# Moving the vector that the expert dots read from PSUM to SBUF, and giving its two banks to the working pool

## Chip, cores and metric

One core of a Trainium2 chip runs the whole program. The metric is device time of one execution in microseconds. The engines are TensorE (PE, with its weight loads as PEld), VectorE (DVE), ScalarE (ACT), GpSimd (POOL) and SyncE (SP). PSUM has eight banks of 128 x 512 float32; SBUF holds everything else on the chip.

## The reference

Two decoder layers on 512 tokens of width 1024, float32. Each layer is a token mixer (gated DeltaNet, a short convolution and differential attention side by side) and then a PEER layer, which is where the change lies:

```python
def peer_ffn(x, w_q, sub_keys, u_tab, v_tab):
    ...
    q = (xf @ w_q).reshape(t, PEER_HEADS, 2, PEER_DKEY // 2)
    scores = jnp.einsum('thpd,hpnd->thpn', q, sub_keys)
    s_top, i_top = lax.top_k(scores, PEER_TOPK)
    ...
    best, pos = lax.top_k(cand, PEER_TOPK)
    expert_idx = jnp.take_along_axis(cand_idx, pos, axis=-1)
    gates = jax.nn.softmax(best, axis=-1)
    ...
        hid = jax.nn.gelu(jnp.einsum('td,thkd->thk', x_blk, u_tab[idx_blk]))
        coef = g_blk * hid
        return jnp.einsum('thk,thkd->td', coef, v_tab[idx_blk])
```

Each token picks 8 heads x 16 = 128 of 16384 experts. For each of them it takes the dot of its normed activation with a row of the U table, and adds a row of the V table times the resulting coefficient. Both rows have 1024 floats.

## The kernel before

**Tiles.** The 512 tokens are 4 tiles of 128, one token per partition; with 2 layers that makes 8 steps, `solo`, `solo`, then three pairs `lead` and `follow`, in which the lead projects for both. A step t computes the mixer and the expert selection of its tile (`stage_a`) and at the same time works off the experts that step t-1 selected. A last step without a mixer does that alone. All engines meet at the end of a step.

**Gathers.** POOL issues one indirect DMA per expert number and token tile (L405): it reads a column of 128 indices from `idxU` or `idxR` in SBUF and brings 128 rows of 4 KB, 512 KB in all, into one of 16 slots of `ring`. Per step there are 128 U gathers and 128 V gathers, 2048 in the program. POOL waits until a slot has been used (`slot_free`) and issues in a fixed order.

**The dots.** For each U row set, DVE waits for the slot (`row_in`), and one instruction multiplies the slot by `n2U`, the normed activations of the tile of the step before, and sums over the 1024 columns (`dot`, L1015, 1024 times; an accumulator read of 82 ns follows each). It frees the slot for POOL. `n2U` is a PSUM tensor of two banks; at the end of a step DVE copies `n2A` (SBUF) to it (L1341).

**The value rows.** ACT builds small weight blocks (L467), and PE multiplies four V slots per unit into `accs`, two PSUM banks (L748).

**The order.** `PLAN` is written by hand: for each kind of step it says at which named point of `stage_a` how many units come, U for a dot, V for four value rows, C, G, S, H, L for the small operations between. Each engine walks through the same list in order, so a unit whose rows are late holds up what is behind it on its engine.

**The working banks.** The other four banks, `work0` to `work3`, rotate over a fixed list of names: `BANK[name] = (i % BANKS, i // BANKS + 1)`. PE waits in `fill` (L710) until the name `BANKS` places back has been emptied, and in `out_of` (L719) for data that ACT or DVE has taken out of a bank. A level m of the DeltaNet inversion has the names X_m, D_m, DT_m; the projections are pj0 to pj7 (and pk0 to pk7 for the second tile of a pair); qT_i and sc_i belong to the selection. ACT clears the semaphores of the other set during the wq products, those of the banks among them.

**The prologue.** It builds constants, transposes the keys through `work0` to `work3`, parks a quarter of them in `n2A`, and transposes the convolution weights into `accs`.

Of the kernel before, what the change touches and what calls it, by code (L numbers as in the profile page):

```python
# [19 lines left out]
P = 128  # L20
D = 1024
# [7 lines left out]
TAPS = 4  # L29
SC_TAPS = 3  # L30
# [22 lines left out]
PG, P_CW, P_SW, P_ON, P_QG, P_SUB, P_NA, P_DT, P_LAM, P_OFF = 0, 2048, 2096, 2102, 2230, 2294, 2358, 2362, 2366, 2367  # L53
# [57 lines left out]
QUARTER = P // UNIT  # L111
WBUFS = 4
AHEAD = 2
BANKS = 4

TAIL_PRODUCTS = {**{f"op{b}": 16 + 2 * b for b in range(2)}, **{f"wq{b}": 20 + 2 * b for b in range(4)}}
PRODUCTS = {"solo": {**{f"pj{b}": 2 * b for b in range(8)}, **TAIL_PRODUCTS}, "lead": {**{f"pk{b}": 2 * b for b in range(8)}, **TAIL_PRODUCTS},
# [4 lines left out]
for _mode, (_a, _b) in PROJ.items():  # L122
    _g = _a + ["xT0", "xT1", "xT2"] + _b + MIXERS
    BANK[_mode] = {n: (i % BANKS, i // BANKS + 1) for i, n in enumerate(_g)}
    FULL[_mode] = {n: sum(i % BANKS == k % BANKS and m not in PRODUCTS[_mode] for k, m in enumerate(_g[:i + 1])) for i, n in enumerate(_g)}


def build(nc, x, rel_bias, attn_norm, w_in, gdn_conv, gdn_a_log, gdn_dt_bias, gdn_out_norm, sc_conv, diff_q_norm,
          diff_k_norm, diff_lambda, diff_subln, w_out, ffn_norm, peer_wq, peer_keys, peer_u, peer_v,
          bucket_onehot, out, strip_scr, keys_scr, par_scr, proj_scr):  # L130
    f32, i32, u32 = mybir.dt.float32, mybir.dt.int32, mybir.dt.uint32
# [3 lines left out]
    ctx = ExitStack()  # L135
    with ctx:
        def sb(name, cols, dt=f32):
            return ctx.enter_context(nc.sbuf_tensor(name, [P, cols], dt))

        def sem(name):  # L140
            return ctx.enter_context(nc.semaphore(name))
# [4 lines left out]
        preA, preB = ring[:, 0:8 * D], ring[:, 8 * D:16 * D]  # L146
        wring = sb("wring", WSLOTS * 2048)
        nT = sb("nT", D)
        n2A = sb("n2A", D)
        proj = sb("proj", IN_W)  # L150
        par = sb("par", P_W)
        state = sb("state", GH * P)
# [3 lines left out]
        ident = sb("ident", P)  # L156
# [14 lines left out]

        work = [ctx.enter_context(nc.psum_tensor(f"work{b}", [P, 512], f32)) for b in range(BANKS)]
        accs = ctx.enter_context(nc.psum_tensor("accs", [P, D], f32))
        n2U = ctx.enter_context(nc.psum_tensor("n2U", [P, D], f32))
        acc = [accs[:, 512 * c:512 * c + 512] for c in range(2)]


# [17 lines left out]
        S = Turn([{n: sem(f"{n}_{p}") for n in late_names} for p in range(2)], {n: sem(n) for n in step_names})  # L195
        full = Turn([[sem(f"bank_full{b}_{p}") for b in range(BANKS)] for p in range(2)])
        free = Turn([[sem(f"bank_free{b}_{p}") for b in range(BANKS)] for p in range(2)])
        TURN = {"solo": 0, "lead": 0, "follow": 1, None: 0}
# [4 lines left out]
        def stale():  # L203
# [11 lines left out]
        pro_load, pro_bias, pro_misc, pro_pool, pro_dve, pro_pe, pro_scr, pro_done = (sem(n) for n in (  # L215
            "pro_load", "pro_bias", "pro_misc", "pro_pool", "pro_dve", "pro_pe", "pro_scr", "pro_done"))
# [4 lines left out]
        def v3(ap, b, c):  # L221
            return ap.rearrange("p (b c) -> p b c", b=b, c=c)
# [140 lines left out]
        def _(pool):  # L363
# [43 lines left out]
            def step(t, a, gathered, first=False):  # L407
                if not gathered:
                    return
                before, seen = rows_of(order(a, first)), {}  # L410
                for _, kind, n, row in order(a, first):
                    if kind == "U":
                        if n % HALF == 0:
                            pool.wait_ge(idx_ready, 2 * t - 1 + n // HALF)
                            pool.sem_inc(drained_tick, 1)
                        slot_free(t, first, row, before, seen)
                        gather(uT, idxU[:, n:n + 1], row)
                    if kind == "V":
                        if n == EARLY or n % NV == 0:
                            pool.wait_ge(idxR_ready, 2 * (t - 1) + n // NV)  # L420
                            pool.sem_inc(drained_tick, 1)
                        for r in range(UNIT):
                            slot_free(t, first, row + r, before, seen)
                            kk = UNIT * unit_of(n) + r
                            gather(vT, idxR[:, kk:kk + 1], row + r)
# [4 lines left out]
        def _(act):  # L430
# [217 lines left out]
            for h in range(4):  # L648
                for q in range(2):
                    i = 2 * h + q  # L650
# [4 lines left out]
                act.dma_start(strip_scr[h], preB[:, 4096 + h * GW:4096 + (h + 1) * GW]).then_inc(pro_scr, 16)  # L655
            for i in range(8):
                act.wait_ge(pro_pe, 9 + i)
                dst = preA[:, 5376 + 512 * i:5888 + 512 * i] if i < 4 else preB[:, 512 * (i - 4):512 * (i - 3)] if i < 6 else n2A[:, 512 * (i - 6):512 * (i - 5)]
                nc.scalar.activation(dst, work[i % 4][:], ACT.Copy).then_inc(pro_keyT, 1)
            act.wait_ge(pro_keyT, 8)  # L660
            act.wait_ge(pro_misc, 16 * 20)
            for l in range(DEPTH):
                o = l * P_W
# [3 lines left out]
            act.wait_ge(pro_done, 1)  # L667
            act.dma_start(keys_scr[0], preA[:, 5376:5376 + 2048]).then_inc(pro_scr, 16)
            act.dma_start(keys_scr[1, :, 0:1024], preB[:, 0:1024]).then_inc(pro_scr, 16)
            act.dma_start(keys_scr[1, :, 1024:2048], n2A[:]).then_inc(pro_scr, 16)  # L670
            for l in range(DEPTH):
                act.dma_start(par_scr[l], preA[:, l * P_W:(l + 1) * P_W]).then_inc(pro_scr, 16)

# [32 lines left out]
        def _(pe):  # L706
# [219 lines left out]
            for h in range(4):  # L926
                for q in range(2):
                    i = 2 * h + q
# [7 lines left out]
            for i in range(8):  # L936
# [3 lines left out]
                for a in range(4):  # L940
                    b = 4 * i + a
                    ins = nc.tensor.transpose(work[i % 4][:, a * P:(a + 1) * P], wring[:, b * P:(b + 1) * P], ident[:])
                ins.then_inc(pro_pe, 1)
            for b in range(12):
                nc.tensor.transpose(accs[:, b * 8:(b + 1) * 8], preB[0:8, 2048 + b * P:2048 + (b + 1) * P], ident[0:8, 0:8])
            for b in range(2):
                ins = nc.tensor.transpose(accs[:, 128 + b * 8:134 + b * 8], preA[0:6, 5120 + b * P:5120 + (b + 1) * P], ident[0:6, 0:6])
            ins.then_inc(pro_pe, 1)
            pe.drain().then_inc(pe_end, 1)
            pe.wait_ge(step_go, 1)  # L950
# [21 lines left out]
        def _(dve):  # L972
            count = {}
            V = nc.vector
# [372 lines left out]
            def plink(ins):  # L1347
                n[0] += 1
                ins.then_inc(pro_chain, 1)
                dve.wait_ge(pro_chain, n[0])  # L1350
# [17 lines left out]
            for l in range(DEPTH):  # L1368
                o = l * P_W
                dl = preA[:, 2 * P_W + l * P:2 * P_W + (l + 1) * P]  # L1370
                for i in range(2):
                    plink(V.tensor_tensor(dl[:, 64 * i:64 * i + 32], dl[:, 64 * i:64 * i + 32], dl[:, 64 * i + 32:64 * i + 64], ALU.mult))
                    plink(V.tensor_reduce(small[:, 2 * l + i:2 * l + i + 1], dl[:, 64 * i:64 * i + 32], AX, ALU.add))
                plink(V.tensor_copy(v3(preA[:, o + P_CW:o + P_CW + 48], 12, TAPS), v3(accs[:, 0:96], 12, 8)[:, :, TAPS * l:TAPS * l + TAPS]))
                plink(V.tensor_copy(v3(preA[:, o + P_SW:o + P_SW + 6], 2, SC_TAPS), v3(accs[:, 128:144], 2, 8)[:, :, SC_TAPS * l:SC_TAPS * l + SC_TAPS]))
                plink(V.tensor_scalar(preA[:, o + P_QG:o + P_QG + 32], preA[:, o + P_QG:o + P_QG + 32], 32 ** -0.5, None, ALU.mult))
                init = 0.8 - 0.6 * math.exp(-0.3 * l)
                plink(V.tensor_scalar(preA[:, o + P_SUB:o + P_SUB + 64], preA[:, o + P_SUB:o + P_SUB + 64], 1.0 - init, None, ALU.mult))
                plink(V.memset(preA[:, o + P_OFF:o + P_OFF + 1], float(l * EXPERTS)))
            V.memset(small[:, 4:5], 0.0).then_inc(pro_lam, 1)  # L1380
            dve.wait_ge(pro_exp, 3)
            for l in range(DEPTH):
                o = l * P_W
# [51 lines left out]
```

## Time and profile before

| | |
|---|---|
| median of three runs | 3661.36 us (3660.16 to 3663.8) |
| the profiled execution | 3663.8 us, its span 3662.1 us |
| mean granted TensorE clock | 0.742 |
| DVE busy | 2369.9 us, 65% |
| PE busy | 2093.7 us, 57% |
| POOL busy | 1985.8 us, 54% |
| ACT busy | 742.3 us, 20% |
| HBM traffic | 1291.02 MB, mean 353 GB/s |
| gathers' share of the DMA engines | 75.4% |

The page gives busy time per engine, and then the span in 40 slices, in which a digit is the busy share in tenths. DMA is the mean busy share of the 16 DMA engines. Waits are inferred from semaphores: "A <- B" says that A's engine stood idle until B came. The chain that ended last is followed back from the last instruction, and "issue" in it is time in which an engine waited for nothing that is shown. A line in the groups can be that of a helper: L405 is every gather, L1015 every dot.

### The profile page before, as it was taken

The page shows a single profiled execution, that of the slowest core. Times are in us where ns is not written, and L with a number is a line of the kernel's source. Part 1 is how long each engine was busy: PE and PEld are TensorE (multiplying, and loading weights), DVE is VectorE, ACT ScalarE, POOL GpSimd, SP SyncE. Part 2 cuts the span into 40 slices and gives each one's busy share as a digit, 9 for nine tenths or more (in the row PEclk, how much of TensorE's full clock was granted, in tenths as well). Part 3 has the DMA queues.
Part 4 walks back from the last instruction along what each step waited for, and adds up shares of the span by engine and source line. Part 5 has one row for each costly group of instructions (what it writes and reads, how often), then busy time and mean ns, then how long its engine had stood idle before and what let it go on. Part 6 is the DMA issues. An engine that isn't in the chain of part 4 may idle for free.

```text
span 3662.1 us, 33714 instructions
## 1 busy us (share of the span) xinstructions
PE 2093.7 (57%) x9182; PEld 973.1 (27%) x9182; DVE 2369.9 (65%) x5560; ACT 742.3 (20%) x1957; POOL 1985.8 (54%) x2067
## 2 busy tenths in 40 slices
PE   6672666578575256667656236757757235642235
PEld 3431342133331032223422023313333013210001
DVE  2529675765766787475774787485674977676640
ACT  2320221212312122111222023111221122120001
POOL 0004346665654757465563756556464675657775
PEclk8875767789777577889868667869878657775556
DMA  8245969999998979999998999999999898999999
GB/s 291 85 144 196 343 208 405 407 397 404 377 351 342 403 296 392 403 363 404 379 362 338 405 340 354 402 365 404 374 353 401 339 396 304 403 370 409 411 409 374
DMA packets 400244, 1291.02 MB, mean 353 GB/s; under 512 B 38111, under 2 KB 82661, under 8 KB 397869
## 3 DMA queue, kind: packets, MB, share of 16 engines
q0 software_dynamic: 294912, 1073.87, 75.4%
q1 hardware_dynamic: 97788, 183.35, 13.7%
q10 hardware_dynamic: 7344, 31.52, 2.1%
q8 instruction: 80, 1.31, 0.1%
q14 instruction: 120, 0.98, 0.1%
HBM read 1274.36 MB, written 14.23 MB: 352 GB/s over the span
## 4 chain that ended last, share of the span: by engine, by line
DVE 32%; DMA 25%; PE 23%; issue 9%; POOL 7%; ACT 3%; SPq 0%; DVEq 0%; POOLq 0%; PEldq 0%; ACTq 0%; PEld 0%
DMA ring<-in_peer_v,idxR 13%; DVE ring L1015 10%; PE work L761 7%; POOL ring L405 7%; DMA ring<-in_peer_u,idxU 6%; PE accs L748 5%; PE work L734 5%; DMA wring<-in_peer_wq 4%; DVE proj L1027 3%; DVE proj L1023 2%; PE work L725 2%; ACT arena L446 2%; PE work L882 2%; DMA wring<-in_w_in 2%; PE work L873 1%
## 5 line engine op out<-in xcount | busy, mean ns | idle before, releaser
L1015 DVE CUSTOM_DVE_ANT_0 ring<-ring,n2U 128x1024 f32<-128x1024 f32 x1024 | 1207.5, 1218 | 473.6 <-DMA ring<-in_peer_u,idxU 456.8
L405 POOL DMA_INDIRECT ring<-in_peer_u,idxU x1024 | 994.6, 971 | 914.6 <-DVE idxU L1277 293.2
L405 POOL DMA_INDIRECT ring<-in_peer_v,idxR x1024 | 986.3, 963 | 742.2 <-PE accs L748 296.6
L748 PE MATMUL accs<-ring,wv 128*32 128x512 f32 x4096 | 722.2, 844 | 924.7 <-DMA ring<-in_peer_v,idxR 810.9
L761 PE MATMUL work<-wring,nT 128*128 128x512 f32 (+1 forms) x1408 | 666.8, 631 | 69.5 <-DMA wring<-in_peer_wq 34.3
L748 PEld LDWEIGHTS accs<-ring,wv 128*32 128x32 f32 x4096 | 149.2, 136 | 1408.5 <-issue 1332.7
L761 PEld LDWEIGHTS work<-wring,nT 128*128 128x128 f32 x1408 | 289.3, 211 | 449.9 <-issue 382.2
L467 ACT ACTIVATE wv<-stack,coefR 128x32 f32<-128x32 f32 x1024 | 238.7, 308 | 539.1 <-PE accs L748 439.0
L446 ACT ACTIVATE proj<-work 128x512 f32<-128x512 f32 (+2 forms) x160 | 79.6, 508 | 786.2 <-PE work L761 705.0
L446 ACT ACTIVATE arena<-work 128x512 f32<-128x512 f32 (+1 forms) x214 | 120.7, 589 | 524.0 <-PE work L725 349.3
L725 PE MATMUL work<-ident,proj 128*128 128x128 f32 x456 | 75.2, 316 | 233.5 <-DVE proj L1051 118.8
L1023 DVE MAX8 proj<-proj 128x8 f32<-128x128 f32 x256 | 52.7, 278 | 198.8 <-ACT proj L446 198.0
L725 PE MATMUL work<-ident,arena 128*128 128x128 f32 x288 | 65.5, 381 | 151.7 <-DVE arena L1209 117.3
L761 PE MATMUL work<-wring,arena 128*128 128x449 f32 x384 | 148.8, 539 | 0.0
L725 PEld LDWEIGHTS work<-ident,proj 128*128 128x128 f32 x456 | 59.8, 162 | 272.1 <-DVE proj L1051 124.1
L734 PE MATMUL work<-arena 128*128 128x128 f32 x768 | 108.3, 294 | 35.4 <-issue 25.9
L1199 DVE CUSTOM_DVE_ANT_0 arena<-work,arena 128x512 f32<-128x512 f32 x64 | 44.2, 691 | 111.3 <-PE work L873 110.1
L734 PEld LDWEIGHTS work<-arena 128*128 128x128 f32 x768 | 98.8, 206 | 51.5 <-issue 38.1
L725 PEld LDWEIGHTS work<-ident,arena 128*128 128x128 f32 x288 | 49.1, 201 | 196.2 <-DVE arena L1209 154.4
L761 PEld LDWEIGHTS work<-wring,arena 128*128 128x128 f32 x384 | 72.6, 189 | 72.3 <-issue 72.3
L1072 DVE TENSOR_TENSOR arena<-arena,par 128x1536 f32<-128x1536 f32 x8 | 14.1, 1761 | 109.0 <-ACT arena L446 109.0
L1015 DVE DVE_READ_ACCUMULATOR2_ANT hid<- 128x1 f32 x1024 | 84.0, 82 | 0.0
(216 smaller groups left out, 2075.5 us busy)
## 6 DMA issues: line engine op xcount, KB each, us to landing
wring<-in_w_in SPq DMA_DIRECT2D x80, 898.0 KB, 13.4
wring<-in_peer_wq SPq DMA_DIRECT2D x64, 1024.0 KB, 20.3
wring<-in_w_out SPq DMA_DIRECT2D x32, 1024.0 KB, 16.7
ring<-in_peer_u,idxU POOLq DMA_INDIRECT x1024, 8.3
ring<-in_peer_v,idxR POOLq DMA_INDIRECT x1024, 12.0
arena<-keys_scr ACTq DMA_DIRECT2D x8, 1024.0 KB, 8.4
proj<-proj_scr ACTq DMA_DIRECT2D x3, 1796.0 KB, 9.9
proj_scr<-n2A ACTq DMA_DIRECT2D x18, 224.5 KB, 7.0
```

Of the source, the lines that this page charges most:

```text
L405: nc.gpsimd.indirect_dma_start(ring[:, s * D:(s + 1) * D], None, table, bass.IndirectOffsetOnAxis(ap=idx, axis=0)).then_inc(row_in[s], 16)
L446: nc.scalar.activation(dst, s, ACT.Copy, **kw).then_inc(free[BANK[mode[0]][name][0]], 1)
L467: nc.scalar.activation(wv[:, d * QUARTER:(d + 1) * QUARTER], stack[:], ACT.Copy, scale=coefR[:, kk:kk + 1]).then_inc(blocks_ready, 1)
L725: ins = nc.tensor.transpose(w[:, i * P:(i + 1) * P], s, ident[:])
L734: ins = nc.tensor.matmul(w[:, i * P:(i + 1) * P], l, r, start=True, stop=True)
L748: ins = nc.tensor.matmul(acc[c][quarter(r), :], wv[:, d * QUARTER:(d + 1) * QUARTER], ring[:, s * D + 512 * c:s * D + 512 * c + 512], star ...
L761: ins = nc.tensor.matmul(w[:, 0:n], left[:, kc * P:(kc + 1) * P], wslot(i, n)[:, k, :], start=(kc == 0), stop=(kc == 7))
L882: ins = nc.tensor.matmul(w[:, 0:64], aTs[:, 512 * (h % 2) + kt * P:512 * (h % 2) + (kt + 1) * P], vcache[:, kt * 256 + 64 * h:kt * 256 + 6 ...
L1015: V.tensor_tensor_reduce(out=rw, in0=rw, in1=n2U[:], scale=1.0, scalar=0.0, op0=ALU.mult, op1=ALU.add, accum_out=hid[:, kk:kk + 1]).then_i ...
L1023: ins = V.max(out=vals[:, 16 * i + o:16 * i + o + 8], in_=src[:, w * i:w * i + w])
L1027: ins = V.max_index(out=inds[:, 16 * i + o:16 * i + o + 8], in_max=vals[:, 16 * i + o:16 * i + o + 8], in_values=src[:, w * i:w * i + w])
L1199: link(V.tensor_tensor_reduce(out=lgs[:, o:o + 512], in0=w[:], in1=win[:, 512 * h:512 * h + 512], scale=1.0, scalar=-3e38, op0=ALU.add, op ...
```

## The change

`n2U` becomes an SBUF tensor of the same size, and `BANKS` goes from 4 to 6, so the rotation runs over six banks. In the prologue the keys that were parked in `n2A` are parked in `n2U`, and the convolution weights are transposed into `work[4]` in place of `accs`. The dot, the copy at L1341 and `PLAN` keep their text.

```diff
-BANKS = 4
+BANKS = 6
...
         n2A = sb("n2A", D)
+        n2U = sb("n2U", D)
...
-        n2U = ctx.enter_context(nc.psum_tensor("n2U", [P, D], f32))
...
-                dst = preA[...] if i < 4 else preB[...] if i < 6 else n2A[:, 512 * (i - 6):512 * (i - 5)]
+                dst = preA[...] if i < 4 else preB[...] if i < 6 else n2U[:, 512 * (i - 6):512 * (i - 5)]
...
-            act.dma_start(keys_scr[1, :, 1024:2048], n2A[:]).then_inc(pro_scr, 16)
+            act.dma_start(keys_scr[1, :, 1024:2048], n2U[:]).then_inc(pro_scr, 16)
...
-                nc.tensor.transpose(accs[:, b * 8:(b + 1) * 8], preB[0:8, ...], ident[0:8, 0:8])
+                nc.tensor.transpose(work[4][:, b * 8:(b + 1) * 8], preB[0:8, ...], ident[0:8, 0:8])
...
-                ins = nc.tensor.transpose(accs[:, 128 + b * 8:134 + b * 8], preA[0:6, ...], ident[0:6, 0:6])
+                ins = nc.tensor.transpose(work[4][:, 128 + b * 8:134 + b * 8], preA[0:6, ...], ident[0:6, 0:6])
...
-                plink(V.tensor_copy(v3(preA[:, o + P_CW:o + P_CW + 48], 12, TAPS), v3(accs[:, 0:96], 12, 8)[...]))
-                plink(V.tensor_copy(v3(preA[:, o + P_SW:o + P_SW + 6], 2, SC_TAPS), v3(accs[:, 128:144], 2, 8)[...]))
+                plink(V.tensor_copy(v3(preA[:, o + P_CW:o + P_CW + 48], 12, TAPS), v3(work[4][:, 0:96], 12, 8)[...]))
+                plink(V.tensor_copy(v3(preA[:, o + P_SW:o + P_SW + 6], 2, SC_TAPS), v3(work[4][:, 128:144], 2, 8)[...]))
```

## Rows read from the trace of the kernel before

**Rows 1.** The page: busy time of the engines, then DMA share and GB/s in 40 slices.

```profile
PE 2093.7 (57%) x9182; PEld 973.1 (27%) x9182; DVE 2369.9 (65%) x5560; ACT 742.3 (20%) x1957; POOL 1985.8 (54%) x2067
...
DMA  8245969999998979999998999999999898999999
GB/s 291 85 144 196 343 208 405 407 397 404 377 351 342 403 296 392 403 363 404 379 362 338 405 340 354 402 365 404 374 353 401 339 396 304 403 370 409 411 409 374
```

**Rows 2.** The waits, longest first in total: us, times, longest us.

```profile
PE accs L748 <- DMA ring<-in_peer_v,idxR: 810.9, 139, 30.7
...
POOL ring L405 <- PE accs L748: 460.7, 107, 16.9
...
POOL ring L405 <- DVE hid L1015: 386.7, 292, 22.7
```

**Rows 3.** Groups by line, the whole span: busy us, mean ns of one, idle before.

```profile
L1015 DVE CUSTOM_DVE_ANT_0 ring<-ring,n2U 128x1024 f32<-128x1024 f32 x1024 | 1207.5, 1218 | 473.6 <-DMA ring<-in_peer_u,idxU 456.8 <-DVE small L1201 2.1 <-DVE arena L1143 1.0
...
L405 POOL DMA_INDIRECT ring<-in_peer_v,idxR x1024 | 986.3, 963 | 742.2 <-PE accs L748 296.6 <-issue 258.6 <-DVE hid L1015 187.0
...
L1259 DVE TENSOR_TENSOR arena<-proj 128x1024 f32<-128x1024 f32 x16 | 19.6, 1225 | 0.6
...
L1341 DVE COPY n2U<-n2A 128x1024 f32<-128x1024 f32 x8 | 9.8, 1228 | 0.3
...
L1288 DVE TENSOR_TENSOR hbuf<-hbuf,accs 128x1024 f32 (+1 forms) x8 | 9.8, 1220 | 96.4 <-PE accs L748 94.6 <-DVE arena L1143 0.9 <-DVE shist L1107 0.9
...
L1230 DVE COPY n2A<-hbuf 128x1024 f32 (+1 forms) x8 | 5.5, 693 | 0.3
```

**Rows 4.** The page: the chain that ended last, by engine and by line.

```profile
DVE 32%; DMA 25%; PE 23%; issue 9%; POOL 7%; ACT 3%; SPq 0%; DVEq 0%; POOLq 0%; PEldq 0%; ACTq 0%; PEld 0%
DMA ring<-in_peer_v,idxR 13%; DVE ring L1015 10%; PE work L761 7%; POOL ring L405 7%; DMA ring<-in_peer_u,idxU 6%; PE accs L748 5%; PE work L734 5%; DMA wring<-in_peer_wq 4%; DVE proj L1027 3%; DVE proj L1023 2%; PE work L725 2%; ACT arena L446 2%; PE work L882 2%; DMA wring<-in_w_in 2%; PE work L873 1%
```

**Rows 5.** The chain that ended last, of 1180 to 1450 us, by line.

```profile
by line: DVE ring L1015 19.6%; DMA ring<-in_peer_v,idxR 10.8%; issue 9.8%; PE accs L748 9.1%; PE work L734 7.1%; POOL ring L405 5.8%; DMA ring<-in_peer_u,idxU 4.0%; PE work L882 2.9%; ACT arena L446 2.3%; PE work L873 2.1%; PE work L725 2.0
```

**Rows 6.** The order of time, dots in a row: start, us taken, what.

```profile
1015.25 0.93 POOL L405 DMA_INDIRECT ring<-in_peer_v,idxR  x1 [0.30 <-issue]
...
1015.41 1.21 DVE L1015 CUSTOM_DVE_ANT_0 ring<-ring,n2U 128x1024 f32<-128x1024 f32 x1
...
1016.55 1.21 DVE L1015 CUSTOM_DVE_ANT_0 ring<-ring,n2U 128x1024 f32<-128x1024 f32 x1
```

**Rows 7.** The order of time, gathers beside a tensor_tensor, three places.

```profile
866.12 1.76 DVE L1070 TENSOR_TENSOR arena<-arena,par 128x1536 f32<-128x1536 f32 x1
866.27 2.41 POOL L405 DMA_INDIRECT ring<-in_peer_v,idxR  x1 [0.30 <-DVE hid L1015]
...
867.91 1.76 DVE L1071 TENSOR_TENSOR arena<-arena 128x1536 f32<-128x1536 f32 x1
...
950.93 0.69 DVE L1143 TENSOR_TENSOR arena<-arena,lmask 128x512 f32<-128x512 f32 x1
950.99 1.44 POOL L405 DMA_INDIRECT ring<-in_peer_v,idxR  x1 [0.30 <-issue]
...
1717.75 1.82 DVE L1070 TENSOR_TENSOR arena<-arena,par 128x1536 f32<-128x1536 f32 x1
1717.78 0.94 POOL L405 DMA_INDIRECT ring<-in_peer_v,idxR  x1 [0.30 <-DVE hid L1015]
```

**Rows 8.** Busy time of L1015 in two stretches: length, busy (instructions), clock, DMA, GB/s.

```profile
940.00:1060.00 120.00, 52.75 (x91) 0.76 0.93 353
1180.00:1450.00 270.00, 123.01 (x210) 0.66 0.94 363
```

**Rows 9.** The same of L405, the gathers.

```profile
940.00:1060.00 120.00, 78.64 (x82) 0.76 0.93 353
1180.00:1450.00 270.00, 180.09 (x184) 0.66 0.94 363
```

**Rows 10.** L710, where PE waits for a used bank: min/median/max ns.

```profile
L710 PEldq EVENT_SEMAPHORE  x381: 51/51/8459, 82.8 to 3223.1; - x191
```

More of the change, by code:

```diff
@@ L657, in _ @@
                 act.wait_ge(pro_pe, 9 + i)
-                dst = preA[:, 5376 + 512 * i:5888 + 512 * i] if i < 4 else preB[:, 512 * (i - 4):512 * (i - 3)] if i < 6 else n2A[:, 512 * (i - 6):512 * (i - 5)]
+                dst = preA[:, 5376 + 512 * i:5888 + 512 * i] if i < 4 else preB[:, 512 * (i - 4):512 * (i - 3)] if i < 6 else n2U[:, 512 * (i - 6):512 * (i - 5)]
                 nc.scalar.activation(dst, work[i % 4][:], ACT.Copy).then_inc(pro_keyT, 1)
@@ L944, in _ @@
             for b in range(12):
-                nc.tensor.transpose(accs[:, b * 8:(b + 1) * 8], preB[0:8, 2048 + b * P:2048 + (b + 1) * P], ident[0:8, 0:8])
+                nc.tensor.transpose(work[4][:, b * 8:(b + 1) * 8], preB[0:8, 2048 + b * P:2048 + (b + 1) * P], ident[0:8, 0:8])
             for b in range(2):
-                ins = nc.tensor.transpose(accs[:, 128 + b * 8:134 + b * 8], preA[0:6, 5120 + b * P:5120 + (b + 1) * P], ident[0:6, 0:6])
+                ins = nc.tensor.transpose(work[4][:, 128 + b * 8:134 + b * 8], preA[0:6, 5120 + b * P:5120 + (b + 1) * P], ident[0:6, 0:6])
             ins.then_inc(pro_pe, 1)
@@ L1373, in _ @@
                     plink(V.tensor_reduce(small[:, 2 * l + i:2 * l + i + 1], dl[:, 64 * i:64 * i + 32], AX, ALU.add))
-                plink(V.tensor_copy(v3(preA[:, o + P_CW:o + P_CW + 48], 12, TAPS), v3(accs[:, 0:96], 12, 8)[:, :, TAPS * l:TAPS * l + TAPS]))
-                plink(V.tensor_copy(v3(preA[:, o + P_SW:o + P_SW + 6], 2, SC_TAPS), v3(accs[:, 128:144], 2, 8)[:, :, SC_TAPS * l:SC_TAPS * l + SC_TAPS]))
+                plink(V.tensor_copy(v3(preA[:, o + P_CW:o + P_CW + 48], 12, TAPS), v3(work[4][:, 0:96], 12, 8)[:, :, TAPS * l:TAPS * l + TAPS]))
+                plink(V.tensor_copy(v3(preA[:, o + P_SW:o + P_SW + 6], 2, SC_TAPS), v3(work[4][:, 128:144], 2, 8)[:, :, SC_TAPS * l:SC_TAPS * l + SC_TAPS]))
                 plink(V.tensor_scalar(preA[:, o + P_QG:o + P_QG + 32], preA[:, o + P_QG:o + P_QG + 32], 32 ** -0.5, None, ALU.mult))
```

## The prediction

> **What bounds the kernel now.** I read the page first: the busy shares, then the DMA and GB/s lines of the 40 slices [rows 1]. No engine is above 65%, but after the ninth slice the DMA share is nearly always 9 or more, at 340 to 410 GB/s: the kernel lives on its gathers, 2048 of 512 KB each. Then the waits [rows 2]: PE waits 811 us for value rows, and POOL, which issues the gathers one by one, waits 461 us for PE and 387 us for DVE to give slots back. Third, the groups by line [rows 3]: DVE waits 457 us for U rows, and a gather occupies POOL for 0.96 us on average. The order of time shows 0.93 to 0.94 us and 0.30 us of issue ahead of it [rows 6], so POOL's pitch is 1.24 us; at 408 GB/s, which many slices reach, the 524 KB of a gather take 1.28 us to move. Those two rates are nearly the same: POOL has very little in hand where it issues without a break. Last, the chain that ended last, whole [rows 4] and in one stretch [rows 5]: of the whole, the dots (L1015) hold 10%, landings of gathers 19%, POOL 7%, issue 9%.
>
> **The change, part by part.**
>
> *The dots read n2U from SBUF.* 1024 instructions (L1015) now have two SBUF inputs, where one was in PSUM. Length first. The custom dot with both inputs in SBUF isn't in the trace; the nearest pair is L1259 (both in SBUF, 1225 ns) beside L1288 (one in PSUM, 1220) [rows 3]. SBUF costs 5 ns more, so 1024 x 5 = 5 us of DVE, of which the chain holds 370 us / 1.145 us = 323 dots, 2 us. The Trainium skill, "VectorE: DVE Perf Modes", section on the TRN2 errata, gives the Vector engine 58 fixed cycles from SBUF and 120 from PSUM. By it each dot would be 62 / 0.96 = 65 ns shorter and the chain 21 us shorter; the pair of rows speaks against that here.
>
> *What the dots do to POOL.* This is the term that matters, and the trace has it. Beside dots in a row, at 1.145 us a dot, a gather takes its 0.93 to 0.94 us [rows 6]. Beside a tensor_tensor with both inputs in SBUF it does not [rows 7]. Started at 866.27 under L1070 (866.12 to 867.88) it took 2.41 and ended at 868.68, 0.80 us after L1070. Started at 950.99 under L1143 (to 951.62) it took 1.44 and ended 0.81 after it. So early in its run a gather needs something that such an instruction holds nearly to its end; then it still needs 0.81 us. It is held by (end of the DVE instruction - its own start - 0.13). L1071, which began 0.03 us after L1070's end, did not hold the first of them again.
> The Trainium skill, "SBUF — State Buffer", section "Who interferes with whom", says that a DVE instruction with two SBUF inputs contends with a GpSimd instruction that reads SBUF. The trace agrees (2.41 us in place of 0.94), if reading the index column is that read. The same section reports a probe in which tensor_tensor did not stall a DMA; by that, gathers would keep their 0.94 us, which these rows do not bear out.
>
> How many gathers meet a dot: 1.22 - 0.13 = 1.09 us per dot in which a start is held. Over the 3342 us with gathers, 1024 x 1.09 / 3342 = 33% of 2048 = 684 gathers, each held 0.55 us on average: 373 us of POOL time, 0.18 per gather. Where does it count? Where weight transfers share the DMA engines, a queue stands ahead of them, and a late issue costs nothing. Elsewhere POOL sets the pace: 940 to 1060 (82 gathers, 45 dots) and 1180 to 1450 (184 gathers, 105 dots) [rows 8, 9]; the counts of rows 8 hold each dot twice, with its accumulator read. Dots cover 150 x 1.09 / 390 = 42% of these 390 us of a pair of tiles (850 us), so 112 gathers are held, 61 us. Over 3342 / 850 = 3.93 pairs that is 241 us, the upper end, if nothing absorbs it. The lower bound inside this case comes from the chain of 1180 to 1450 [rows 5]: landings 14.8%, POOL 5.8% and two thirds of issue make 27%. The 270 us hold 184 x 0.42 x 0.55 = 43 us of delay; 43 x 0.27 x 3.93 = 46 us. POOL's 847 us of waits for slots absorb a part, since a late gather then simply waits less. I take 75 us, nearer the low end, because the chain's share is what this execution shows. Below, the bound is nothing, if the absorption is complete; late next would be the U rows (457 us of DVE waits) and value rows (811 us of PE waits).
>
> *Dots held by gathers.* A gather already reading delays the DVE: L1070 at 1717.75, started beside the gather of 1717.78, took 1.82 against 1.76 [rows 7]. With half of the chain's 323 dots so met, 160 x 0.06 = 10 us. Above, if each dot waits 0.1 us, 32 us; below, 0.
>
> *The copy into n2U* (L1341, 8 times) goes SBUF to SBUF: 1228 ns becomes the 693 of L1230 [rows 3]. It stands ahead of the meeting of all engines, so all 8 x 0.535 = 4 us may be gained; if PE or ACT is later there, nothing.
>
> *Six banks.* PE waits on a used bank at L710: 381 records, median 51 ns [rows 10]. Its long ones (8.5 us at most) carry two waits, for the bank and for data. Following the list of names, the bank four names back was emptied already because the data come from it or later: D_m needs X_(m-1), DT_m needs D_(m-1), sc_i needs qT_i, product pj_b in lead needs pj_(b-2), whole products earlier. The cover is this dependency; if it fails in one place per tile by half a microsecond, 8 x 0.5 = 4 us could be gained. I take 0. The prologue's transposes into work[4] and its keys kept in n2U have the same sizes and order as before: 0. ACT clears four more semaphores per tile, between products that PE still computes.
>
> Sum: 75 + 2 + 10 - 4 = +83 us. The profiled execution took 3663.8 us (span 3662.1), 2.4 above the median of 3661.4. So 3663.8 + 83 - 2.4 = 3744; I say 3742.
>
> **The rivals.**
> 1. *Runs of dots shut POOL out.* Dots in a row start 0.08 us before the one ahead has ended [rows 6], whereas the held gathers of rows 7 got in where 0.03 us lay between. If the gap is too small, a gather waits for a whole run. For: no row shows a gap that small. Against: 1.145 less the hold of about 1.06 leaves 0.08 us free. With runs of four dots a held gather waits some 2.3 us instead of 0.55; with a third of the gathers held less often (400) and half absorbed, 400 x 2.3 / 2 = +460, less what POOL's shorter waits return, so about +300: 3960. It decides from two dots per wait.
> 2. *Absorbed.* Slots come free late anyway, and the queue of 3 or more gathers covers 0.55 us. For: the chain has 19% in landings and only 7% in POOL itself, so a late issue is often not a late landing. Against: at 1.24 against 1.28 us POOL makes up only 0.04 us per gather, so delays add up until the queue is empty. Sum: 10 + 2 - 4 = +8: 3669, within or just over the uncertainty.
> 3. *The custom dot does not hold what tensor_tensor holds*, and the change does nothing but move the copy: -4 + 2, 3659. For: a custom instruction with two SBUF inputs is nowhere in the trace. Against: L1070 and L1143 differ in shape and line and act alike.
> 4. *Faster: weights land earlier.* Late gathers shorten the queue that weight transfers share; the chain has 6% for wring landings [rows 4], 220 us. If each is a fifth shorter, -44; with the gathers' delay absorbed, +8 - 44 = -36: 3625. It decides from 7 us net, that is from 7% off these landings. Against: while weights move, the queue refills because POOL is ahead.
> 5. *Faster: shorter dots*, by the fixed cost of PSUM being larger. It decides from 35 ns per dot (323 x 35 ns = 11, plus the copy's 4, less 8); at 50 ns, 323 x 50 = -16 with absorbed gathers, 3653. L1259 beside L1288 speaks against it.
>
> **How the numbers follow.** Forecast 0.62; rival 1, 0.12; rival 2, 0.10; rival 3, 0.05; rival 4, 0.08; rival 5, 0.03. The forecast's own range is 3695 (46 in place of 75, dots unheld) to 3905 (all 241). To leave out no more than 2 in 10, the range is 3660 to 3910: it drops rivals 4 and 5 and most of rival 1. A measurement of this kernel tells a change from none at about 0.2%, 7 us. Slower: forecast, rival 1, half of rival 2 = 0.79. Same: half of rival 2, rival 3 = 0.10. Faster: 0.11.
>
> **What the profile after would show.** Right: the dots' mean at 1220 to 1230 with a tail (or up to 1290); the gathers' means up from 0.97 to about 1.15 with single ones near 2 us, always ending 0.8 after a dot; more waiting of DVE and PE for ring landings, fewer POOL waits for slots; GB/s below 353; L1341 at 690. L710 still at a median near 51. Wrong: gathers at 0.94 beside dots (rival 3); means above 1.5 (rival 1); POOL busy up by 300 us and the span unchanged (rival 2); shorter wring landings (rival 4).

## The result and the profile after

The changed kernel takes 3754.6 us (3751.9 to 3766.6, 4 runs) beside 3662.6 us for the kernel before in the same rounds: a ratio of 1.0257, 95% interval 1.0234 to 1.0282. It is slower by 92 us. The forecast was 3742 us, 81 us slower than the median it started from.

The page of the changed kernel, the lines that answer to [rows 1] and [rows 4]:

```profile
PE 2101.1 (56%) x9182; PEld 982.1 (26%) x9182; DVE 2378.8 (63%) x5560; ACT 742.3 (20%) x1957; POOL 2374.1 (63%) x2067
...
DMA  8145869999999979999999989999999897999999
GB/s 301 65 140 222 310 211 402 407 374 405 336 377 356 353 287 365 404 343 404 355 363 360 400 286 344 402 343 404 372 347 402 338 352 284 384 376 367 409 407 378
...
DVE 32%; PE 22%; DMA 19%; issue 13%; POOL 10%; ACT 3%; SPq 0%; POOLq 0%; DVEq 0%; PEldq 0%; ACTq 0%; PEld 0%
DMA ring<-in_peer_v,idxR 10%; POOL ring L405 10%; DVE ring L1015 10%; PE work L761 6%; PE accs L748 5%; PE work L734 5%; DMA wring<-in_peer_wq 4%; DMA ring<-in_peer_u,idxU 3%; DVE proj L1027 3%; DVE proj L1023 2%; PE work L725 2%; ACT arena L446 2%; DMA wring<-in_w_in 2%; PE work L882 1%; DVE idxR L1301 1%
```

POOL's busy time is what has moved: 1985.8 to 2374.1 us, +388; PE and DVE have 7 and 9 us more. The bytes are the same 1291 MB, so the GB/s line is lower here and there (the ninth to eleventh slices were 397 404 377 and are 374 405 336). In the chain POOL goes from 7% to 10%, issue from 9% to 13%, DMA from 25% to 19%. Next the groups by line, as in [rows 3] (busy us, mean ns of one, idle before):

```profile
L405 POOL DMA_INDIRECT ring<-in_peer_u,idxU x1024 | 1228.8, 1200 | 769.6 <-issue 299.7 <-DVE idxU L1277 294.5 <-DVE hid L1015 101.6
L1015 DVE CUSTOM_DVE_ANT_0 ring<-ring,n2U 128x1024 f32<-128x1024 f32 x1024 | 1217.8, 1224 | 531.1 <-DMA ring<-in_peer_u,idxU 515.2 <-DVE small L1201 2.0 <-DVE arena L1143 1.0
L405 POOL DMA_INDIRECT ring<-in_peer_v,idxR x1024 | 1140.4, 1114 | 599.7 <-issue 286.5 <-PE accs L748 212.9 <-DVE hid L1015 100.3
...
L1341 DVE COPY n2U<-n2A 128x1024 f32<-128x1024 f32 x8 | 5.5, 694 | 0.3
```

A U gather took 971 ns on average and takes 1200, a V gather 963 and takes 1114. The dots are 6 ns longer. The copy at L1341 went from 1228 to 694 ns. Then the waits (us in total, times, longest), as in [rows 2]:

```profile
PE accs L748 <- DMA ring<-in_peer_v,idxR: 901.8, 151, 30.8
...
POOL ring L405 <- issue: 586.2, 1919, 0.7
DVE ring L1015 <- DMA ring<-in_peer_u,idxU: 515.2, 229, 9.0
...
POOL ring L405 <- PE accs L748: 286.7, 87, 17.4
POOL ring L405 <- DVE hid L1015: 201.9, 41, 17.8
```

and the one line of the kernel before that was not shown ahead:

```profile
POOL ring L405 <- issue: 516.3, 1648, 2.3
```

These lines make a balance of POOL, which issues the last gather 16 us before the end. Busy +388.3, issue +69.9, waiting for PE to free slots 460.7 to 286.7, -174.0, waiting for DVE 386.7 to 201.9, -184.8. The sum is +99.4 us, and the span grew from 3662.1 to 3760.2, +98.1. So of 388 us by which gathers are held, shorter waits for slots give back 359. What is left is 29 us, and 70 us of issue with it: 271 more gathers than before found their slot free (1919 against 1648), and each then shows the 0.30 us that otherwise lies inside a wait. Together that is a quarter of the 388. PE waits 902 us for value rows instead of 811, DVE 515 us for U rows instead of 457.

What holds a gather is in the order of time, a run of dots (start, us taken, what):

```profile
352.45 1.22 DVE L1015 CUSTOM_DVE_ANT_0 ring<-ring,n2U 128x1024 f32<-128x1024 f32 x1
352.50 1.98 POOL L405 DMA_INDIRECT ring<-in_peer_u,idxU  x1 [0.30 <-issue]
...
353.60 1.22 DVE L1015 CUSTOM_DVE_ANT_0 ring<-ring,n2U 128x1024 f32<-128x1024 f32 x1
...
354.74 1.22 DVE L1015 CUSTOM_DVE_ANT_0 ring<-ring,n2U 128x1024 f32<-128x1024 f32 x1
354.79 1.99 POOL L405 DMA_INDIRECT ring<-in_peer_u,idxU  x1 [0.30 <-issue]
...
355.89 1.22 DVE L1015 CUSTOM_DVE_ANT_0 ring<-ring,n2U 128x1024 f32<-128x1024 f32 x1
...
357.04 1.22 DVE L1015 CUSTOM_DVE_ANT_0 ring<-ring,n2U 128x1024 f32<-128x1024 f32 x1
357.08 1.99 POOL L405 DMA_INDIRECT ring<-in_peer_u,idxU  x1 [0.30 <-issue]
```

In [rows 6], a run of dots in the kernel before, a gather takes 0.93 us. Here the first gather starts at 352.50, 0.05 after a dot, takes 1.98 and ends at 354.48, 0.81 us after that dot's end at 353.67. That is the 0.81 of [rows 7]. But look at the next one: it starts at 354.79, again 0.05 after a dot, and so on. POOL and DVE run in step, one gather to two dots, at 2.29 us in place of 1.24. Counted over all 2048 gathers, 221 took more than 1.9 us and 440 more 1.0 to 1.9; before it was 4 and 157. Some 200 neighbours are 2.27 to 2.31 us apart, before 2. The gathers over 1.9 us make about 227 of the 388 us; the rest are held for shorter times.

The rule holds over the whole trace and not only in this run. 462 gathers began inside a dot, more than 0.13 us ahead of its end, and 456 of them ended 0.78 to 0.84 us after that dot; in the kernel before, 28 of 738 did. And 226 of the 462 began within 0.1 us of the dot's start, where even spread would put about 42: gathers come to the dots in step and not at random.

### The profile page after: what moved, and what is told of

The parts are those of the page before. It is cut to its first block, busy times and chain, and to the rows that moved or that the text cites. A ratio compares the mean times of both kernels' runs of the same rounds, so it can differ in the third digit from the quotient of the medians.

```text
span 3760.2 us, 33736 instructions
## 1 busy us (share of the span) xinstructions
PE 2101.1 (56%) x9182; PEld 982.1 (26%) x9182; DVE 2378.8 (63%) x5560; ACT 742.3 (20%) x1957; POOL 2374.1 (63%) x2067
## 3 DMA queue, kind: packets, MB, share of 16 engines
q1 hardware_dynamic: 97788, 183.35, 13.4%
## 4 chain that ended last, share of the span: by engine, by line
DVE 32%; PE 22%; DMA 19%; issue 13%; POOL 10%; ACT 3%; SPq 0%; POOLq 0%; DVEq 0%; PEldq 0%; ACTq 0%; PEld 0%
DMA ring<-in_peer_v,idxR 10%; POOL ring L405 10%; DVE ring L1015 10%; PE work L761 6%; PE accs L748 5%; PE work L734 5%; DMA wring<-in_peer_wq 4%; DMA ring<-in_peer_u,idxU 3%; DVE proj L1027 3%; DVE proj L1023 2%; PE work L725 2%; ACT arena L446 2%; DMA wring<-in_w_in 2%; PE work L882 1%; DVE idxR L1301 1%
## 5 line engine op out<-in xcount | busy, mean ns | idle before, releaser
L405 POOL DMA_INDIRECT ring<-in_peer_u,idxU x1024 | 1228.8, 1200 | 769.6 <-issue 299.7
L1015 DVE CUSTOM_DVE_ANT_0 ring<-ring,n2U 128x1024 f32<-128x1024 f32 x1024 | 1217.8, 1224 | 531.1 <-DMA ring<-in_peer_u,idxU 515.2
L405 POOL DMA_INDIRECT ring<-in_peer_v,idxR x1024 | 1140.4, 1114 | 599.7 <-issue 286.5
L1015 DVE DVE_READ_ACCUMULATOR2_ANT hid<- 128x1 f32 x1024 | 84.2, 82 | 0.0
## 6 DMA issues: line engine op xcount, KB each, us to landing
wring<-in_w_in SPq DMA_DIRECT2D x80, 898.0 KB, 13.3
```

Source lines behind the costliest of these rows:

```text
L405: nc.gpsimd.indirect_dma_start(ring[:, s * D:(s + 1) * D], None, table, bass.IndirectOffsetOnAxis(ap=idx, axis=0)).then_inc(row_in[s], 16)
L1015: V.tensor_tensor_reduce(out=rw, in0=rw, in1=n2U[:], scale=1.0, scalar=0.0, op0=ALU.mult, op1=ALU.add, accum_out=hid[:, kk:kk + 1]).then_i ...
```

## The experiments

All were timed in rounds with the kernel before on the same chip. Ratios are to it, with 95% intervals.

**Which half of the change.** Four working banks again, n2U left in SBUF:

```diff
-BANKS = 6
+BANKS = 4
...
-                nc.tensor.transpose(work[4][:, b * 8:(b + 1) * 8], ...)
+                nc.tensor.transpose(accs[:, b * 8:(b + 1) * 8], ...)
```

> The changed kernel with four working banks as before (the prologue's convolution weights in accs again); n2U stays in SBUF. Theory (all of the loss is n2U's place): as the changed kernel, 1.0257 of before, 3755 us within 8, L405's mean 1.16 us. Rival (the six banks gain or cost something themselves): more than 8 us away from 3755, below it if they cost, above it if they gain.

Measured: 1.0266 (1.0238 to 1.0294), 3759.7 us. Its gathers:

```profile
L405 POOL DMA_INDIRECT ring<-in_peer_u,idxU x1024 | 1240.2, 1211 | 758.3 <-issue 300.0 <-DVE idxU L1277 293.0 <-DVE hid L1015 98.0
...
L405 POOL DMA_INDIRECT ring<-in_peer_v,idxR x1024 | 1130.6, 1104 | 603.5 <-issue 283.7 <-PE accs L748 218.9 <-DVE hid L1015 100.9
```

The same ratio as the change and the same gathers. The two banks are worth nothing that can be measured; the whole loss is where n2U lies.

**How a gather is held.** The prediction held each gather by chance, for half a dot on average. The run above suggests another rule: a gather that was let in at the end of a dot's hold comes back 1.24 us later, when the second dot after it has just begun. Two kernels with four working banks keep the vector twice and choose per dot:

```diff
                 link(V.tensor_copy(n2U[:], n2A[:]))
+                link(V.tensor_copy(n2P[:], n2A[:]))
...
-                V.tensor_tensor_reduce(out=rw, in0=rw, in1=n2U[:], ...
+                V.tensor_tensor_reduce(out=rw, in0=rw, in1=(n2U if kk % 2 == 0 else n2P)[:], ...
```

n2U is in SBUF, n2P in PSUM. The other has `kk // 8 % 2 == 0`.

> Four banks; the vector is kept twice, in SBUF and in PSUM (one more copy per step, 1.23 us, 10 us in all). The dots of expert numbers 0 to 7 of every 16 read SBUF, those of 8 to 15 read PSUM. Theory 'two dots per gather' (in a run of SBUF dots a gather waits for nearly a whole dot every time, so that gathers and every second dot keep step): whole runs are either held or free, so half the extra POOL time, POOL busy about 2180 us, and half the loss: 3705 to 3720 with the copy. Theory 'share of time' (each gather is held by chance, in proportion to the time that SBUF dots fill): the same, half of it, about 2180 us and 3710.

> The same, but every second dot reads SBUF and every other one PSUM. 'Two dots per gather': once a gather has been held by an SBUF dot, the next one comes 1.24 us later, just after the next SBUF dot but one has begun, and is held again, so that the PSUM dots between help little: at least 70% of the extra POOL time, POOL busy 2250 us or more, time 3730 to 3750 with the copy. 'Share of time': half as many SBUF dots hold half as many gathers, POOL busy about 2180 us, time about 3710.

Measured: in blocks 1.0117 (1.0088 to 1.0147), 3710.1 us, POOL busy 2172.8 us, 105 gathers over 1.9 us. Alternating 1.0256 (1.0229 to 1.0284), 3760.2 us, POOL busy 2276.5 us, 202 such gathers. Both carry the second copy, 8 times 1.23 us or 10 us in all, which can make up to 0.3 of these per cent. With that in mind, half of the dots in blocks cost about half or a little less, with 48% of the extra POOL time; half of them, every second one, cost nearly all, with 75% of it and 202 of the 221 longest gathers. The order of time in the alternating kernel shows why:

```profile
345.13 1.22 DVE L1016 CUSTOM_DVE_ANT_0 ring<-ring,n2U 128x1024 f32<-128x1024 f32 x1
345.18 1.98 POOL L406 DMA_INDIRECT ring<-in_peer_u,idxU  x1 [0.30 <-issue]
...
346.28 1.21 DVE L1016 CUSTOM_DVE_ANT_0 ring<-ring,n2P 128x1024 f32<-128x1024 f32 x1
...
347.42 1.22 DVE L1016 CUSTOM_DVE_ANT_0 ring<-ring,n2U 128x1024 f32<-128x1024 f32 x1
347.46 1.99 POOL L406 DMA_INDIRECT ring<-in_peer_u,idxU  x1 [0.30 <-issue]
...
348.57 1.21 DVE L1016 CUSTOM_DVE_ANT_0 ring<-ring,n2P 128x1024 f32<-128x1024 f32 x1
...
349.71 1.22 DVE L1016 CUSTOM_DVE_ANT_0 ring<-ring,n2U 128x1024 f32<-128x1024 f32 x1
349.75 1.98 POOL L406 DMA_INDIRECT ring<-in_peer_u,idxU  x1 [0.30 <-issue]
```

Each gather begins 0.05 us after a dot that reads n2U, the SBUF copy, and waits it out. The dot on n2P in between could have let it start, but at that moment the gather is still running. Holding by chance would give half of the extra POOL time; the lock-step gives this. POOL's busy time came as expected (2250 us or more), but the expected 3730 to 3750 us was too low, and why 75% of the POOL time costs nearly all of the loss stays open.

**Breaking the step.** If the step is what costs, more DVE work can make the kernel faster:

```diff
                                        accum_out=hid[:, kk:kk + 1]).then_inc(usedU, 1)
+                link(V.memset(small[:, 180:181], 0.0))
```

> The changed kernel with one memset of a single column behind each dot, whose end DVE waits for, so that dots in a row are about 1.28 us apart in place of 1.145 (this adds 1024 small instructions, some 100 to 150 us of DVE). 'Two dots per gather': the next gather now arrives at the end of a dot and not just after the start of one, so gathers keep pace with the dots at about 1.0 us; POOL busy below 2200 us, and the time is about that of the changed kernel: 60 us regained, 45 lost to the spacing, 3740 (3715 to 3765). 'Share of time': POOL busy stays near 2370 us, and the spacing comes on top: 3800 us.

> The kernel before with the same memset behind each dot, so that its dots in a row are about 1.29 us apart too; n2U stays in PSUM. This is the control of the spaced dots: what spacing costs by itself. If DVE's pace in the runs matters for the end (323 dots of the chain, half of them in rows, by 0.15 us), +25 us: 1.007; the gathers stay at 0.97 us. Then the spaced kernel with n2U in SBUF, 1.0111, has only 15 us left of the cost of held gathers. If DVE's pace doesn't matter, 1.000, and the spaced kernel still pays some 40 us for 170 us of POOL time.

Measured: with n2U in SBUF 1.0111 (1.0088 to 1.0134), 3702.7 us; the control in PSUM 1.0096 (1.0076 to 1.0116), 3699.8 us. The spaced kernel is 52 us faster than the changed one, with 1024 instructions more, and 12 us below the range that I expected (3715 to 3765). Its order of time and its groups:

```profile
344.95 0.98 POOL L405 DMA_INDIRECT ring<-in_peer_u,idxU  x1 [0.30 <-issue]
...
345.19 1.23 DVE L1015 CUSTOM_DVE_ANT_0 ring<-ring,n2U 128x1024 f32<-128x1024 f32 x1
...
346.24 0.99 POOL L405 DMA_INDIRECT ring<-in_peer_u,idxU  x1 [0.30 <-issue]
...
346.49 1.23 DVE L1015 CUSTOM_DVE_ANT_0 ring<-ring,n2U 128x1024 f32<-128x1024 f32 x1
...
347.54 0.99 POOL L405 DMA_INDIRECT ring<-in_peer_u,idxU  x1 [0.30 <-issue]
```

```profile
L1015 DVE CUSTOM_DVE_ANT_0 ring<-ring,n2U 128x1024 f32<-128x1024 f32 x1024 | 1255.0, 1226 | 470.9 <-DMA ring<-in_peer_u,idxU 423.1 <-DVE small L1017 5.0 <-DVE small L1202 2.1
L405 POOL DMA_INDIRECT ring<-in_peer_u,idxU x1024 | 1091.7, 1066 | 845.5 <-issue 302.3 <-DVE idxU L1278 294.4 <-DVE hid L1015 133.5
L405 POOL DMA_INDIRECT ring<-in_peer_v,idxR x1024 | 1059.7, 1035 | 675.4 <-issue 287.4 <-PE accs L748 236.6 <-DVE hid L1015 151.4
```

Dots are 1.29 us apart and gathers take 0.99: here every gather arrives close to the end of a hold, and over the trace 609 of the 933 that begin inside a dot do so 1.0 to 1.1 us after its start. 24 gathers are left above 1.9 us; the control in PSUM has 19. POOL is still busy for 159 us more than in the control (2156.4 and 1997.2), but that is worth only the difference of 1.0111 and 1.0096, 0.15%, less than the intervals. So once the step is gone and the dots are this far apart, n2U in SBUF costs next to nothing, and nearly all of this kernel's loss is what the spacing costs alone: 0.147 us per dot, 35 us. One reading is not excluded: dots 1.29 us apart are slower than POOL's pitch of 1.24, so the slower DVE can also absorb holds that would cost something beside faster dots. At a quarter of its length the 159 us would be 40, and they cost about 5.

**Dots 10 ns further apart.** The same memset without the wait, each in a column of its own (`V.memset(gapt[:, kk:kk + 1], 0.0)`):

> The changed kernel with a one-column memset behind each dot that nothing waits for, so that dots in a row are about 1.21 us apart in place of 1.146 (and 1.29 in the spaced kernels). 'Two dots per gather': the next gather's moment comes 1.24 us after the last hold ended, which is 0.03 us behind the end of the next dot's hold and ahead of the dot after it: it gets in. Gathers that take over 1.9 us go from 221 to under 60, and the time falls to about 1.006 of before, 3685 us. 'Share of time': the dots fill as much time as ever, over 200 such gathers, 1.026 plus the spacing, 1.030.

> Its control, the kernel before with the same memset. Spacing by 0.147 us cost 0.96% (1.0096), so 0.065 us costs about 0.4%: 1.004. The difference to the same spacing with n2U in SBUF is the cost of held gathers without the lock-step: under 0.5%.

Measured: 1.0168 (1.0134 to 1.0202) in SBUF, 1.0029 (1.0014 to 1.0045) in PSUM. The memset spaced the dots by far less than expected, since it overlaps the end of the dot: in runs the median distance went from 1.142 to 1.150 us in the control and from 1.146 to 1.159 in SBUF. A part of that median is dots that gathers had lengthened; between dots of ordinary length it went from 1.146 to 1.155 us in SBUF. Yet gathers above 1.9 us fell from 221 to 147, and with them the means:

```profile
L406 POOL DMA_INDIRECT ring<-in_peer_u,idxU x1024 | 1180.1, 1152 | 779.1 <-issue 299.5 <-DVE idxU L1279 293.5 <-DVE hid L1016 111.5
L406 POOL DMA_INDIRECT ring<-in_peer_v,idxR x1024 | 1123.4, 1097 | 628.6 <-issue 287.3 <-PE accs L749 232.7 <-DVE hid L1016 108.6
```

Less the controls, what n2U in SBUF costs goes from 2.57% to 1.39% with some 10 ns of spacing and to 0.15% with 146 ns: a tenth of the spacing bought half of the gain. The order of time shows how:

```profile
347.10 1.27 DVE L1016 CUSTOM_DVE_ANT_0 ring<-ring,n2U 128x1024 f32<-128x1024 f32 x1
347.11 0.94 POOL L406 DMA_INDIRECT ring<-in_peer_u,idxU  x1 [0.30 <-issue]
...
348.31 1.21 DVE L1016 CUSTOM_DVE_ANT_0 ring<-ring,n2U 128x1024 f32<-128x1024 f32 x1
348.35 1.97 POOL L406 DMA_INDIRECT ring<-in_peer_u,idxU  x1 [0.30 <-issue]
```

The gather that begins 0.01 us after a dot's start gets in, takes its 0.94 us and makes the dot 1.27 us long; the next one begins 0.04 us after a dot's start and is held. 150 dots took over 1240 ns here, each with a gather of under 1.0 us beginning within 0.05 us of its start; in the changed kernel it was 28. So a small shift decides which of the two goes first. The expectation was right in direction and wrong in size: 147 long gathers lie between its "under 60" and the rival's "over 200", and 1.0168 between 1.006 and 1.030, since the dots never came to 1.21 us apart.

**What POOL time is worth.** Does any 390 us more on POOL cost 92 us? A first filler was a memset of 16 columns behind every gather with a wait for its end, alone and on top of the change:

```diff
                nc.gpsimd.indirect_dma_start(...).then_inc(row_in[s], 16)
+                nc.gpsimd.memset(fill[:], 0.0).then_inc(lag, 1)
+                pool.wait_ge(lag, 1)
+                pool.sem_clear(lag)
```

> The kernel before with a memset of 16 columns on POOL behind every gather, whose end POOL waits for, and a cleared semaphore: POOL's pitch rises evenly by some 0.2 to 0.3 us, dots and n2U unchanged. Theory 'POOL time is what counts': the end moves by about a quarter of the added POOL time as long as that is near 390 us (the changed kernel: 98 us of 388), and by more above it, since the pitch then lies above the 1.28 us that the DMA engines need for a gather: with 0.2 us (410 us) 1.03, with 0.3 us (610 us) 1.05 to 1.08. Rival (the cost comes from where the held gathers lie, beside dots, and not from POOL's time): under 1.01.

> The changed kernel with the same filler on POOL. 'Two dots per gather': in a run of dots the next gather would in any case have come just after the start of a dot and waited for its end; a filler of 0.2 us only takes a part of that wait, so it costs nothing there, and the sum of both is less than the parts: the distance to the kernel with the filler alone is well under the 2.6% of the change, 1.5% or less. 'Share of time' or any cause that simply adds: the filler's cost and the change's cost add up, 2.6% above the kernel with the filler alone, or more since POOL is then the pace everywhere.

Measured: 1.2334 (1.2313 to 1.2354) alone, 1.2849 (1.2825 to 1.2874) on top of the change. The filler was three times what was meant:

```profile
1504.91 0.94 POOL L407 DMA_INDIRECT ring<-in_peer_v,idxR  x1 [0.96 <-POOL fill L408]
...
1505.85 0.13 POOL L408 MEMSET fill<- 128x16 f32 x1
...
1506.94 1.01 POOL L407 DMA_INDIRECT ring<-in_peer_u,idxU  x1 [0.96 <-POOL fill L408]
```

The wait and the clear keep POOL from starting the next gather for 0.96 us, so its pitch is 1.87 to 2.03 us and POOL is the pace nearly everywhere. On top of that the change costs not less but more, 4.2%: its held gathers (POOL busy 2258.9 to 2468.0, +209) move the end by 189 us, nine tenths of it. My expectation, that the sum would be less than the parts (1.5% or less for the change), didn't come true; the one that adds the causes did. The step of two dots forms here too: 119 neighbours are 2.27 to 2.31 us apart, with the filler alone 14. It just needs shorter holds, about 0.26 us on a pitch of 2.03, so only 40 gathers are above 1.9 us. What these two show is that a held gather costs nearly its full time once POOL has nothing in hand.

A lighter filler, the same memset behind every second gather without a wait for its end ahead of the next gather:

> The kernel before with a 16-column memset on POOL (0.13 us) behind every second gather, without waiting for its end (the filler before it added 0.63 to 0.79 us to every gather, much more than meant). It should add 0.2 to 0.3 us to every second gather, 200 to 300 us of POOL time, spread evenly. 'POOL time counts, whatever adds it': about a quarter to a third of it, 1.014 to 1.025. Rival (POOL time that does not lie beside the dots is absorbed): under 1.008.

> The changed kernel with the same light filler. 'Two dots per gather': beside a run the filler lies inside the time that the next gather would have waited, so it costs less than it does alone: under 1.0257 plus half of the light filler's own cost. Adding causes: 1.0257 plus all of it, or more, since POOL has less in hand.

Measured: 1.0001 (0.9986 to 1.0017) and 1.0259 (1.0228 to 1.029). The first lies under the rival's 1.008, but neither says anything on the theory, because the filler adds hardly any POOL time between gathers: it fits into the 0.30 us between two gathers, which shrink to 0.18:

```profile
1195.95 0.12 POOL L411 MEMSET fill<- 128x16 f32 x1
1196.25 0.94 POOL L407 DMA_INDIRECT ring<-in_peer_v,idxR  x1 [0.18 <-POOL fill L411]
...
1197.50 0.94 POOL L407 DMA_INDIRECT ring<-in_peer_v,idxR  x1 [0.30 <-issue]
```

The last one is sized from that, 256 columns behind every gather of the kernel before:

> The kernel before with a 256-column memset on POOL behind every gather (the small one fitted into the 0.30 us between two gathers and added nothing). A gather takes 0.94, the memset about 0.31, and 0.18 us pass before the next gather, so POOL's pitch rises evenly from 1.24 to about 1.43 us: 0.19 us per gather, 390 us in all, the same POOL time as the changed kernel adds, but never beside the dots in particular. 'POOL time counts, whatever adds it': the same loss, 1.020 to 1.032. 'A pitch above the 1.28 us of the DMA engines counts more, because it holds everywhere and not only in runs of dots': 1.04 to 1.08. 'Only what lies beside the dots counts': under 1.01.

Measured: 1.0421 (1.0403 to 1.0439), 3819.4 us.

```profile
L407 POOL DMA_INDIRECT ring<-in_peer_u,idxU x1024 | 1006.8, 983 | 657.5 <-remote 481.6 <-POOL fill L411 174.3 <-DVE hid L1023 1.6
L407 POOL DMA_INDIRECT ring<-in_peer_v,idxR x1024 | 998.3, 975 | 464.1 <-remote 292.0 <-POOL fill L411 168.8 <-DVE hid L1023 3.3
...
L411 POOL MEMSET fill<- 128x256 f32 x2048 | 675.5, 330 | 1.4
```

The pitch is 1.434 us, 0.19 more, as meant, 390 us over all. Spread evenly they cost 155 us, where the same amount in the runs of dots costs 92. So POOL time does count away from the dots too, which excludes the reading that only the place beside dots matters. And it counts more when it is everywhere. A pitch of 1.43 lies above the 1.28 us that the DMA engines need for a gather at 408 GB/s, so that the queue of gathers stays shorter. Gathers land 6.3 and 6.5 us after issue in the median, while the kernel before had 8.3 and 12.0. That this is the reason for the larger share is an argument from these numbers; no run isolates it.

## Why the prediction was right, and where its steps missed, point by point

- *A gather is held by (end of the DVE instruction - own start - 0.13) and then needs 0.81 us.* Shown in the held gather above, 353.67 + 0.81 = 354.48, and in 456 of the 462 that began inside a dot's hold. The custom dot does what tensor_tensor did, so rival 3 falls. The Trainium skill, "SBUF — State Buffer", section "Who interferes with whom", names the contention of a two-input DVE instruction with a reading GpSimd instruction, and the trace agrees, 1.98 us beside 0.94. That it is the read of the index column is still an inference; no run takes that read away. The probe reported there, in which tensor_tensor did not stall a DMA, is not what these gathers do.
- *684 gathers held by 0.55 us, 373 us.* The sum was 388 us, by luck of two errors that cancel: only some 500 more gathers than before take over 1.0 us (661 against 161), and 388 us over 500 is 0.78 us each. Holding by chance was wrong; in runs it is a step of two dots.
- *Rival 1, runs shut POOL out.* Its question was whether the 0.08 us between two holds are enough. They are: none of the 462 ended later than 0.9 us after the dot in which it began, so no gather waited for two dots. What the rival foresaw at its edge, being late for the gap each time, is what happened. Alternating dots and spaced dots show it.
- *75 us reach the end, out of 46 to 241.* This is the term that carried the forecast. The total of +92 less the other terms as measured (about 2 for the dots and -4 for the copy) leaves 94 us, 24% of the POOL time. The chain's share of 27% in the stretch of 1180 to 1450 was a good price for a unit of POOL time; but taken over the POOL-paced stretches alone it gave 46, and over all 388 us it gives 105. My 75 lay between by choice, and that the total came within 11 us of the forecast is in part luck. The 46 was also too low by its own working: it holds one of the two POOL-paced stretches, and 61 x 0.27 x 3.93 for both is 65.
- *The range.* Two of its sums are slips. With 46 in place of 75 and the dots unheld the time is 3705, not 3695, and with all 241 it is 3910, not 3905. Neither changes the forecast.
- *Dots held by gathers, 10 us.* Too large. A dot's mean grew by 6 ns, and 5 of them are SBUF in place of PSUM, as L1259 beside L1288 said. That leaves 1 ns per dot for the holding, under 1 us in the 323 dots of the chain. Only 28 dots took more than 1240 ns. The largest dot took 1295 ns.
- *Dots 5 ns longer from SBUF.* Measured 6 (1218 to 1224). Dots would have had to become some 46 ns shorter for rival 5 to win (8 + 7 us over 323 dots; its 35 ns counts the copy's 4 us twice), so it falls. The Trainium skill, "VectorE: DVE Perf Modes", section on the TRN2 errata, lists 58 fixed cycles from SBUF and 120 from PSUM, by which a dot would be an estimated 65 ns shorter. The trace disagrees.
- *The copy, -4 us.* 1228 to 694 ns, 8 x 0.534.
- *Six banks, nothing.* The kernel with four has the same ratio, and the waits for a bank are as in [rows 10]:

```profile
L710 PEldq EVENT_SEMAPHORE  x375: 51/51/8627, 81.1 to 3313.0; - x188
```

- *Rival 4, weights land earlier.* Of its mechanism one part is there. The median landing of the wq weights falls from 20.3 to 16.0 us, a fifth, but that of the w_in weights stays (13.4 and 13.3), and the weights keep their 6% of the chain, so nothing of it reached the end. Before and after:

```profile
wring<-in_peer_wq SPq DMA_DIRECT2D x64, 1024.0 KB, 20.3
...
wring<-in_peer_wq SPq DMA_DIRECT2D x64, 1024.0 KB, 16.0
```

- *Rival 2, absorbed.* Three quarters are absorbed, in the waits for slots, but not the rest.

## What to carry to other kernels

Before moving an operand of a frequent DVE instruction from PSUM to SBUF, look at what GpSimd does at that moment: beside a DVE instruction with two SBUF inputs, in this trace a gather waits for its end. Two engines that block each other can fall into step, as these did at pitches of 1.24 and 1.146 us, and then a mean delay by chance doesn't describe it; put the two pitches side by side and follow one round by hand. What a delay on the issuing engine is worth depends on what that engine has in hand: here a quarter of its length in the changed kernel, four tenths when it was spread evenly, nine tenths when POOL was nearly always the pace. None of the kernels tried beats the one before; with n2U in SBUF, the spaced dots are the best at 1.0111.

## What the runs showed of the hardware beyond that

- A gather that waits for a dot is let in before the next one, although the records of the two dots overlap by 0.08 us.
- A shift of some 10 ns changes who goes first: dots 1.146 us apart (median) give 221 gathers above 1.9 us, 1.159 give 147, 1.292 give 24. A gather that gets in ahead of a dot's reads makes that dot about 60 ns longer.
- Between two gathers POOL has room for a 0.12 us memset at no cost, whereas waiting for that memset's semaphore and clearing it makes the pitch 0.63 to 0.79 us longer.
